# Weight-sum DMAs and token-sum splits moved to earlier units in a decoder layer

## The diff under test

Two schedules are shifted. The ScalarE rounding and the VectorE subtraction of each FFN token sum stand two units earlier; the token sums themselves stay. Of the 14 early weight-sum steps, four instead of two start in the stage of `w_pool_br`, four units apart instead of eight; every attention round then issues the two steps that follow, and the last two, not four, are left for the stage of `w_attn_br`, six units apart. The work and the data are the same.

```diff
-    XS_AT, XS_HIGH_AT, XS_LOW_AT = tuple(range(9, 25, 2)), (14, 18, 22, 26), (16, 20, 24, 28)
+    XS_AT, XS_HIGH_AT, XS_LOW_AT = tuple(range(9, 25, 2)), (12, 16, 20, 24), (14, 18, 22, 26)
...
-        weight_sum_steps(V_YP, 0, 2, 0, EARLY_SUMS, 8)
+        weight_sum_steps(V_YP, 0, 4, 0, EARLY_SUMS, 4)
         for i in range(ND):
-            weight_sum_steps(V_ATT + 24 * i + 6, 2 + 2 * i, 4 + 2 * i, 0, EARLY_SUMS, 5)
+            weight_sum_steps(V_ATT + 24 * i + 6, 4 + 2 * i, 6 + 2 * i, 0, EARLY_SUMS, 5)
...
-        weight_sum_steps(V_YA + 2, 10, 2 * EARLY_SUMS + 2, 0, EARLY_SUMS, 7)
+        weight_sum_steps(V_YA + 2, 12, 2 * EARLY_SUMS + 2, 0, EARLY_SUMS, 6)
```

## The computation

```python
y_a = mla_branch(q_lat, c_kv, k_pe, positions, g_q_a, w_q_b, g_kv_a, w_kv_b) @ w_attn_br
y_p = pool_branch(u_pool, w_pool_grp, pool_scale) @ w_pool_br
merged = sigmoid(gate_a) * y_a + sigmoid(gate_p) * y_p
x = x + rmsnorm(merged @ w_mix_out, g_mix_post)
h = rmsnorm(x, g_mem_pre); mem_n = rmsnorm(mem, g_mem_kv)
x = x + rmsnorm(memory_xattn(h, mem_n, w_mem_q, w_mem_kv, w_mem_o), g_mem_post)
h = rmsnorm(x, g_ffn_pre)
x = x + rmsnorm(conv_gated_ffn(h, w_ffn_in, conv_w, conv_b, w_ffn_out), g_ffn_post)
```

## The kernel as it stood

| quantity | value |
|---|---|
| time, median of 3 | 1762.48 us (1762.31 to 1762.55) |
| profiled execution: its own time | 1762.31 us |
| profiled execution: span | 1760.6 us |
| TensorE (PE) busy | 1750.4 us, 99% |
| VectorE (DVE) busy | 1201.8 us, 68% |
| ScalarE (ACT) busy | 954.4 us, 54% |
| GpSimd (POOL) busy | 139.6 us, 8% |
| share of TensorE in the chain that ended last | 97% |
| mean granted TensorE clock | 0.998 |

### Profiler output for the unedited kernel

How to read it: one execution, slowest core, us unless ns; L and a number is a source line. 1 busy time by engine, 2 the same in 40 slices (tenths; PEclk the granted TensorE clock), 3 DMA queues, 4 the chain that set the end, 5 groups by cost and what they waited for, 6 DMA issues and landing times.

```text
span 1760.6 us, 25237 instructions
## 1 busy us (share of the span) xinstructions
PE 1750.4 (99%) x8906; PEld 1477.0 (84%) x8906; DVE 1201.8 (68%) x1685; ACT 954.4 (54%) x1295; POOL 139.6 (8%) x212
## 2 busy tenths in 40 slices
PE   9999999999999999999999999999999999999998
PEld 7888888888888788888888888888888888888886
DVE  6555565655457877676665487777777788897666
ACT  7555565665446665554555574444444444465554
POOL 4000101111100110000000101111111000000002
PEclk9999999999999999999999999999999999999999
DMA  8478977969896675686445569999999965678785
GB/s 301 147 233 221 246 230 186 253 190 256 238 287 242 211 245 183 214 272 236 166 144 169 190 230 285 276 284 286 270 283 273 276 196 184 197 248 291 236 276 200
DMA packets 227208, 411.65 MB, mean 234 GB/s; under 512 B 19734, under 2 KB 46278, under 8 KB 225734
## 3 DMA queue, kind: packets, MB, share of 16 engines
q1 hardware_dynamic: 202742, 340.51, 58.2%
q0 software_dynamic: 22848, 58.73, 16.7%
q10 hardware_dynamic: 1552, 11.54, 1.7%
HBM read 406.55 MB, written 62.91 MB: 267 GB/s over the span
## 4 chain that ended last, share of the span: by engine, by line
PE 97%; DVE 2%; ACT 0%; issue 0%; DVEq 0%; POOL 0%; POOLq 0%; ACTq 0%
PE bank L1308 18%; PE bank L707 11%; PE bank L709 11%; PE bank L708 11%; PE bank L1310 9%; PE bank L1039 7%; PE bank L1041 7%; PE bank L1040 7%; PE bank L1135 3%; PE bank L1234 3%; PE bank L1136 2%; PE bank L1235 2%; PE bank L921 2%; PE bank L732 1%; DVE wlo L2024 1%; PE bank L922 1%
## 5 line engine op out<-in xcount | busy, mean ns | idle before, releaser
L2024 DVE TENSOR_TENSOR wlo<-raw,whi 128x1024 fp32r<-128x1024 f32 (+1 forms) x646 | 793.4, 1232 | 490.0 <-ACT whi L1471 281.9
L1471 ACT ACTIVATE whi<-raw 128x1024 fp32r<-128x1024 f32 x312 | 330.1, 1060 | 369.9 <-PE bank L1310 209.6
L1308 PE MATMUL bank<-actA,whi 128*128 128x512 f32 x1344 | 472.0, 394 | 0.0
L1310 PE MATMUL bank<-actA,wlo 128*128 128x256 f32 x1344 | 380.1, 283 | 0.0
L1308 PEld LDWEIGHTS bank<-actA,whi 128*128 128x128 f32 x1344 | 252.4, 188 | 58.3
L1433 ACT ACTIVATE whi<-raw 128x1024 fp32r<-128x1024 f32 x174 | 184.4, 1061 | 151.9 <-PE bank L1041 143.0
L1310 PEld LDWEIGHTS bank<-actA,wlo 128*128 128x128 f32 x1344 | 252.7, 188 | 0.0
L1457 ACT ACTIVATE whi<-raw 128x1024 fp32r<-128x1024 f32 (+1 forms) x159 | 166.5, 1050 | 134.7 <-PE bank L709 55.6
L707 PE MATMUL bank<-whi,actA 128*128 128x512 f32 x460 | 187.4, 407 | 0.0
L709 PE MATMUL bank<-whi,actA 128*128 128x512 f32 x460 | 181.5, 395 | 0.0
L708 PE MATMUL bank<-wlo,actA 128*128 128x512 f32 x460 | 181.4, 394 | 0.0
(11 more groups left out here) (372 smaller groups left out, 2581.9 us busy)
## 6 DMA issues: line engine op xcount, KB each, us to landing
raw<-in_w_ffn_in SPq DMA_DIRECT2D x88, 1024.0 KB
raw<-in_w_in SPq DMA_DIRECT2D x46, 1024.0 KB
raw<-in_w_ffn_out SPq DMA_DIRECT2D x76, 512.0 KB, 5.1
raw<-weight_sums SPq DMA_DIRECT2D x56, 512.0 KB, 5.5
raw<-in_w_attn_br SPq DMA_DIRECT2D x16, 1024.0 KB
raw<-in_w_mem_kv SPq DMA_DIRECT2D x16, 1024.0 KB
raw<-in_w_mem_q SPq DMA_DIRECT2D x16, 1024.0 KB
raw<-in_w_mem_o SPq DMA_DIRECT2D x16, 1024.0 KB
```

Of the source, the lines that this page charges most:

```text
L1308: pe.matmul(dst[:, :], whi[:, s, o:o + P], actA[:, :, kt, :], start=(kt == 0), stop=False)
L1310: mm = pe.matmul(dst[:, 0:S], wlo[:, s, o:o + P], actA[:, 0, kt, :], start=False, stop=(kt == KD - 1))
L1471: act.activation(whi[:, ks % AHEAD, 0:w], raw[:, c, ks % 2, 0:w], ACT.Copy).then_inc(hi_done, 1)
L2024: dve.tensor_tensor(wlo[:, vs % AHEAD, 0:w], raw[:, c, vs % 2, 0:w], f32(whi[:, vs % AHEAD, 0:w]), ALU.subtract).then_inc(lo_done, 1)
```

## Measured

The kernel now needs 0.85% more time.

| | before | after |
|---|---|---|
| time, median | 1762.51 us (1762.31 to 1762.64, 4 runs) | 1776.95 us (1775.34 to 1780.7, 4 runs) |
| span of the profiled execution | 1760.6 us | 1774.7 us |
| TensorE, DVE, ACT busy | 1750.4, 1201.8, 954.4 us | 1754.9, 1201.7, 953.0 us |
| first to last matmul (line L1039) of the FFN's output product | 1518.2 to 1751.8 us, 233.6 us | 1529.6 to 1765.9 us, 236.3 us |

The ratio is 1.0085 (95% interval 1.0067 to 1.0103): slower by 14.4 us. The last line splits the 14.1 us of the two spans: the output product starts 1529.6 - 1518.2 = 11.4 us later, and lasts 236.3 - 233.6 = 2.7 us longer. The larger part lies ahead of everything that the moved token-sum splits touch.

The account below looks back on a forecast made before the run. TensorE was taken to bound the kernel, with VectorE nearly full in the output product. Weight-sum steps 0 us, token-sum splits 2.4 + 0.3 - 0.2 = 2.5 us, giving 1765.0 us, range 1762.3 to 1766.6.

Parts of the forecast that it names:

- so the weights land in time: Earlier weight-sum steps: DMA traffic moves into an earlier stage where ScalarE waits 40.0 us for TensorE; forecast 0 us.
- about 2.4 us near unit 22: FFN output product: ScalarE and VectorE wait for each other at moved token-sum roundings, 2.5 us before unit 22; TensorE loses 2.4.
- 0.3 us two units later: Third residual moved ahead of unit 23 adds 1.14 us to the queue, of which perhaps 0.3 us shows.
- a small deduction: The engines' small spare time in the output product takes off some 0.2 us.
- forecast 0.5, 1.0, 1.0: VectorE idle before unit 22: about 0.5 us at the first copy, 1.0 us each at the second and third.
- the way out: Hand-overs overlap ScalarE's existing waits for TensorE, the loss vanishes, relieved DMA queue helps: 1762.0 us; no chance of its own.

## Afterwards

### Why the prediction was wrong

The prediction was 1765.0 us with a range of 1762.3 to 1766.6; the kernel took 1776.95 us.

**The main cause, and the step that failed.** The prediction gave the moved weight-sum DMAs 0 us, "so the weights land in time". They cost 10.5 us when they alone were moved (1773.36 against 1762.82 us), and that is most of the 14.4 us. The mechanism: the first attention round opens with 16 loads (of `w_q_b` and `w_kv_b`) in rows of 512 and 256 bytes. The moved schedule puts accumulating DMAs of GpSimd right beside them, where before GpSimd issued none from 133 to 170 us. The loads then get 5.37 MB instead of 6.90 MB through in the 42 us around them (136 to 178 us), the weights come late, and TensorE, which had no wait at all there, is idle 6.8 us. Behind each wait it also runs for a while at the lower clock, 0.43 instead of 0.23 us from one 512-column matmul to the next. In the whole change this cost about 3.0 us beside 7.7 us of idle time.

- It is the place, not the number of steps: the same four steps released 24 units earlier took 1763.53 us, the kernel before with one pair of steps put on the short-row loads, and so with no more steps up to the end of that round, 1773.1 us (the kernel before beside both: 1762.82 us).
- It takes both sides: with the loads in long rows the moved schedule took 1763.29 us; with the first six steps overwriting instead of adding, 1764.51 us, both against 1763.05 us for the kernel before. The adding beside long rows costs nothing that can be told from none; the short rows beside plain copies may still cost 1.5 us (the interval is -0.4 to +3.0 us), against 10.5 us where both meet.
- How the two sides act together is seen in the packets. Beside adding steps, from 160 to 168 us, 660 packets of loads at 0.5 KB went out beside 484 packets of sums at 2.0 KB, and the loads got 0.33 MB; with 2 KB rows 446 packets beside 467, and the loads got 0.87 MB. An adding packet takes no longer than a copying one, 0.21 us, but carries 2.0 KB instead of 3.9 KB, so that adding keeps the engines busy about twice as long for the same bytes. Over the 42 us the loads got 5.37 MB beside adding steps, 7.25 MB with long rows and 7.82 MB without adding. The Trainium skill ("DMA: Bandwidth & Descriptors", Queues, rings and completion order) says that each DMA engine takes turns between the queue rows that have work, one whole packet at a time. By that rule a queue of short rows moves fewer bytes per turn than its neighbour; the counts of packets and bytes agree with that, though no row shows the order in which an engine took them, nor that what the profile counts as a packet is one turn.

**How the reading went wrong.** The prediction took as evidence one row, the largest of ScalarE's waits from 90 to 260 us: 40.0 us, for TensorE; no row of that view named a load. That says that the loads had landed in time under the traffic of that time, not with how much time to spare. Such a row could not show that the quiet of GpSimd's queue from 133 to 170 us, and the head loads in it, belonged together. GpSimd's own timeline and that of SP's queue, both in the trace of the kernel before, would have shown it, laid over each other with the new release points drawn in.

**The token-sum splits: right in mechanism and near in size.** The prediction said that ScalarE, reaching a token sum too early, would wait for VectorE, VectorE would then wait for the weight copy behind it, and TensorE would lose about 2.4 us near unit 22 and 0.3 us two units later, 2.5 us after a small deduction. (22 is the turn of the loop; the weight unit split in it is 22 + `AHEAD` = 26.) Alone, this part cost 3.0 us (1765.8 against 1762.82 us); in the traces the output product lasted 236.3 us instead of 233.6, 2.7 us more. VectorE's idle time at the handovers was 0.94 us each (forecast 0.5, 1.0, 1.0), and TensorE's longest wait, 1.74 us, stood at just that unit; there it had lost 2.3 us, and 0.4 us more came within the next 6 us. The prediction had also listed as the way out that these waits might overlap with waits which ScalarE had for TensorE anyway. Most of them did: ScalarE waited 1.39, 2.00, 4.01 and 5.26 us for the sums, 12.7 us in all, of which 2.7 us reached TensorE.

**What was gained by the change.** Nothing that shows in the time: no load of weight sums was awaited before. From 500 to 800 us TensorE was idle 0.36 us before, 0.33 us with the steps alone and 0.05 us in the whole change, so that even these few tenths cannot be put down to the moved steps.

### What to carry to other kernels

Before a background DMA stream is released earlier, lay its new start times over the issue times of the foreground loads, and look for loads in short rows: here an accumulating stream that cost nothing beside 2 KB rows took 10.5 us beside rows of 512 and 256 bytes, and a stream of plain copies there 1.5 us, which the measurement cannot tell from none. A row that says that nobody waits for loads is no measure of their slack. And an engine that works ahead in program order must not reach a hand-over earlier than its partner can serve it, for then everything behind the hand-over waits too.

### What was not expected of the hardware

- An accumulating stream is dear in engine time: from 136 to 178 us the sums took 12.3% of the 16 engines' time per MB, and 8.2% where the additions among them were left out. An adding packet takes the 0.21 us of a copying one and carries 2.0 KB instead of 3.9 KB.
- Where loads are delayed, their issue can last long, and what stands behind it on the queue starts later: one issue of a `w_kv_b` load lasted 10.24 us on SP's queue against at most 0.70 us before, and the `w_in` loads behind it started at 171.90 instead of 158.11 us.
- The kernels that lose time also scatter: 5.4 us over four runs with the whole change (1775.34 to 1780.7), 4.1 us over four with the steps alone, against 2.1 us over 19 runs of the kernel before beside the latter. But the four steps released 24 units earlier, which cost nothing that can be told from none, scatter by 3.3 us over ten runs, so the meeting of the two streams is not shown to be the reason.
